# Three chained transformer blocks: values centred instead of head results, an earlier first weight load, an early split of the attended values, 43 gated-linear tiles

### Which function is being tuned?

```python
# retention, 8 heads of 128 value channels: yr is a weighted sum over tokens of the values v
yr = _retention_chunkwise(qh, kh, v, log_gamma)
mu = jnp.mean(yr, axis=-1, keepdims=True)              # over the 128 channels of a head
var = jnp.mean(jnp.square(yr - mu), axis=-1, keepdims=True)
yr = (yr - mu) * lax.rsqrt(var + EPS) * gn_w + gn_b
y_ret = jax.nn.silu(g) * yr
x = _layer_norm(ALPHA * x + concat(y_ssd, y_ret) @ w_out, ...)

# cross-attention, 4 heads of 256 channels
p = jax.nn.softmax(q @ k.T * 256 ** -0.5)
x = _layer_norm(ALPHA * x + (p @ v) @ w_o, ...)

# gated linear unit: 2 x 2752 channels
h = _causal_dwconv(x @ w_up + b_up, conv_w, conv_b)
a, u = jnp.split(h, 2, axis=-1)
x = _layer_norm(ALPHA * x + (jax.nn.silu(a) * u) @ w_down, ...)

# third block: the 4 heads of the matrix memory are normalised in the same way over their 128 channels
```

### What was edited?

It has seven parts. (1) The start is no longer a block of its own: the first slab of `w_xbc` is sent before the tables, the input is sent in two halves with a semaphore each, and TensorE runs 16 products of the ones table while it waits. (2) `w_z` has a lead of 21 slots in place of 14. (3) VectorE subtracts the mean over each head's channels from the values, in retention two heads and one token tile at a time (16 times), in the matrix memory four heads at a time (4 times); the products with ones that took the mean of the results, and the subtraction after them, go, in both blocks. `w_mixu` has a lead of 8. (4) In the attention ScalarE writes the rounded high part of the result directly, VectorE the low part, and the first units of `w_xo` are split there as well. (5) The gated linear has 43 tiles in place of 44: the last 64 channels of both halves share one. (6) The first weights of the third block are rounded ahead of the norm's squares, into another place. (7) `limit` leaves out the tile that no longer exists.

```diff
 def load_start(s, sync):
-    with s.nc.Block() as block: ... (base, params, x, then wait for all)
+    half = DT // 2 * T
+    sync.dma_start(s.base[:], s.I["base"]).then_inc(s.tables_loaded.sem, 16)
+    for dst, src in ((s.par[:], s.I["params"]), (s.xflat[:, 0:half], s.I["x"][:, 0:half])):
+        sync.dma_start(dst, src).then_inc(s.start_loaded.sem, 16)
+    sync.dma_start(s.xflat[:, half:], s.I["x"][:, half:]).then_inc(s.input_loaded.sem, 16)
...
         def _(sync):
+            if parts[0].first == 0:
+                load_static(sync, 0)
             if sync_first:
                 sync_first(sync)
...
+    def warm(pe):
+        pe.wait_ge(s.tables_loaded.sem, s.tables_loaded.at(16))
+        for _ in range(16):
+            pe.matmul(s.ps[7][:, 0:P], s.ones, s.ones, start=True, stop=True)
...
-    ... Beside(20, 1.0, on_pe, on_act, on_dve, lead=14))      # w_z
+    ... Beside(20, 1.0, on_pe, on_act, on_dve, lead=21))
...
+def centre_values(dve, step, values, heads, sums):
+    x = values.rearrange("p (h c) -> p h c", h=heads)
+    step(dve.tensor_reduce(sums, x, AX.X, ALU.add))
+    step(dve.tensor_scalar(sums, sums, -1.0 / P, None, ALU.mult))
+    return dve.tensor_tensor(x, x, sums.unsqueeze(2).broadcast_to([P, heads, P]), ALU.add)
...
 # retention, on_dve
+            j, a = divmod(n, TT)
+            centre_values(dve, step, s.vt[:, a, 2 * j * RET_DV:2 * (j + 1) * RET_DV], 2, s.small[...])
             x.weigh(dve, n)
...
 # mix (beside w_mixu)
-    def mean(pe, h):
-        if h >= 2:
-            pe.wait_ge(cen_ready.sem, cen_ready.at(h - 1))
-        pe.matmul(s.ps[2 + h % 2][:], s.ones, y(h), start=True, stop=True).then_inc(mean_ready.sem, 1)
...
-        for h in range(heads):
-            dve.wait_ge(mean_ready.sem, mean_ready.at(h + 1))
-            dve.scalar_tensor_tensor(y(h), s.ps[2 + h % 2][:], -1.0 / P, y(h), ALU.mult, ALU.add).then_inc(cen_ready.sem, 1)
...
-                   Beside(20, 0.95, on_pe, on_act, on_dve, load_memory))
+                   Beside(20, 0.95, on_pe, on_act, on_dve, load_memory, lead=8))
...
 # attention
+            def low(u):
+                for m in range(units[u].pieces):
+                    o = outs.index((u, m))
+                    dve.wait_ge(s.act_hi.sem, s.act_hi.at(o + 1))
+                    dve.tensor_tensor(attended.lo(o), s.ps[6 + o % 2], attended.hi(o).bitcast(F32), ALU.subtract).then_inc(s.act_lo.sem, 1)
...
-                    act.activation(units[u].out(m), s.ps[6 + o % 2][row:row + units[u].channels, :], ACT.Copy).then_inc(o_done.sem, 1)
+                    act.activation(attended.hi(o), s.ps[6 + o % 2], ACT.Copy).then_inc(s.act_hi.sem, 1)
...
+                if n == 2:
+                    next_high(act)
...
 # gated linear
-        part("w_up", ..., take, after=convolve, side=silu, ...),
+        part("w_up", ..., take, after=convolve, side=silu, limit=UP_TILES, ...),
+        elif t == UP_TILES - 1:          # silu, on ScalarE
+            act.activation(gated[0:UP_REST, t // 2, :], acc[0:UP_REST, 0, :], ACT.Silu, ...)
+            act.activation(acc[0:UP_REST, 1, :], acc[UP_REST:P, 0, :], ACT.Identity, ...)
...
 # the norm ahead of the third block, on_act
+        first_weights()
         act.wait_ge(self.there[0].sem, self.there[1])
...
-        first_weights()
...
 # matrix memory, on_dve; normed.means and normed.centre are removed
         spatial.scale(dve, step)
+        for a in range(TT):
+            centre_values(dve, step, s.mv[:, a, :], memory.HEADS, s.small[...])
         spatial.take(dve)
```

More of the change, by code:

```diff
@@ L36 @@
 D_FF, FF_TILES = 2752, 22
+UP_TILES, UP_REST = 43, 64
 ALPHA = 2.0 ** 0.25
@@ L110, in lay_out @@
     a["w_xq"], a["w_xo"] = slabs(i["w_xq"][0], 256), slabs(i["w_xo"][0], 256)
-    up, pad = i["w_ffn_up"][0], FF_TILES * P - D_FF
+    up = i["w_ffn_up"][0]
     def pairs(v):
-        v = np.pad(v.reshape(-1, 2, D_FF), ((0, 0), (0, 0), (0, pad)))
-        return v.reshape(-1, 2, FF_TILES, P).transpose(0, 2, 1, 3).reshape(v.shape[0], -1)
+        v = v.reshape(-1, 2, D_FF)
+        whole, rest = v[:, :, :(FF_TILES - 1) * P], v[:, :, (FF_TILES - 1) * P:]
+        whole = whole.reshape(-1, 2, FF_TILES - 1, P).transpose(0, 2, 1, 3).reshape(v.shape[0], -1)
+        return np.concatenate([whole, rest.reshape(v.shape[0], -1)], 1)
     a["w_up"] = slabs(pairs(up), 256)
@@ L131, in lay_out @@
         param(f"ln{n}_b", cols(i[f"ln{n}_b"], 8))
-    param("b_up", cols(pairs(np.asarray(i["b_ffn_up"])), 2 * FF_TILES))
+    param("b_up", cols(pairs(np.asarray(i["b_ffn_up"])), UP_TILES))
     for k in range(3):
-        param(f"ffn_conv{k}", cols(pairs(np.asarray(i["ffn_conv_w"][0, k:k + 1])), 2 * FF_TILES))
-    param("ffn_conv_b", cols(pairs(np.asarray(i["ffn_conv_b"])), 2 * FF_TILES))
+        param(f"ffn_conv{k}", cols(pairs(np.asarray(i["ffn_conv_w"][0, k:k + 1])), UP_TILES))
+    param("ffn_conv_b", cols(pairs(np.asarray(i["ffn_conv_b"])), UP_TILES))
     w = i["w_in_2"][0]
@@ L335, in __init__, with part @@
         self.src, self.tiles, self.hi, self.lo, self.made = src, tiles, hi, lo, False
-def part(name, act, evac, tile=P, n=T, tokens=0, by="act", steps=0, block_diag=False, side=None, side_steps=0, side_after=None, written_out=False, pe_before=None, sync_before=None, evac_before=None, after=None, made_by=None, act_at=None, seam=None, low_by="pool", more_room=None):
+def part(name, act, evac, tile=P, n=T, tokens=0, by="act", steps=0, block_diag=False, side=None, side_steps=0, side_after=None, written_out=False, pe_before=None, sync_before=None, evac_before=None, after=None, made_by=None, act_at=None, seam=None, low_by="pool", more_room=None, limit=None):
     p = Names()
     p.after, p.made_by, p.act_at, p.seam, p.low_by, p.more_room = after, made_by, act_at or {}, seam, low_by, more_room
+    p.limit = limit
     p.written_out, p.pe_before, p.sync_before, p.evac_before = written_out, pe_before, sync_before, evac_before
@@ L493, in tiles @@
             for k in ks:
+                if input_there:
+                    input_there(act, k)
                 act.activation(split.hi(k), split.src(k), ACT.Copy).then_inc(s.act_hi.sem, 1)
@@ L510, in _ @@
                 if p.first == 0:
-                    for slab in range(RING):
+                    for slab in range(1, RING):
                         load_static(sync, slab)
@@ L529, in _ @@
         def _(pe):
+            if pe_start:
+                pe_start(pe)
             def token_products(p, j):
@@ L862, in linears_in_a_row @@
             for u in range(p.width // P):
+                if p.limit is not None and j * (p.width // P) + u >= p.limit:
+                    continue
                 for c in range(pieces):
@@ L1603, in store_by_token, with load_start @@
     return evac
[L1606 to L1614, removed]
+def centre_values(dve, step, values, heads, sums):
[3 more added lines that the diff above has]
+    return dve.tensor_tensor(x, x, sums.unsqueeze(2).broadcast_to([P, heads, P]), ALU.add)
+def load_start(s, sync):
+    half = DT // 2 * T
[3 more added lines that the diff above has]
+    sync.dma_start(s.xflat[:, half:], s.I["x"][:, half:]).then_inc(s.input_loaded.sem, 16)
 def conv_tap(dve, dst, src, taps, k, t):
@@ L1704, in rotate, with first_function, input_there @@
             conv(dve, step, 8 + t // 2)
+    def first_function(act):
+        act.wait_ge(s.tables_loaded.sem, s.tables_loaded.at(16))
+        act.activation(s.small[:, 240:241], s.ones[:, 0:1], ACT.Copy)
+    def input_there(act, k):
+        if k == 0:
+            act.wait_ge(s.start_loaded.sem, s.start_loaded.at(32))
+        if k == DT // 2:
+            act.wait_ge(s.input_loaded.sem, s.input_loaded.at(16))
+    def warm(pe):
+        pe.wait_ge(s.tables_loaded.sem, s.tables_loaded.at(16))
+        for _ in range(16):
+            pe.matmul(s.ps[7][:, 0:P], s.ones, s.ones, start=True, stop=True)
     linears(s, [
@@ L1710, in first_projection @@
         part("w_v", x, store_by_token(s.vt, TT), tokens=TT, pe_before=partners, side=rotate, evac_before=silu_beside),
-    ], sync_last=load_rope, pool_end=next_low)
+    ], act_start=first_function, sync_first=lambda sync: load_start(s, sync), sync_last=load_rope, pool_end=next_low, pe_start=warm, input_there=input_there)
     s.loaded.passed(16)
+    s.tables_loaded.passed(16)
+    s.start_loaded.passed(32)
+    s.input_loaded.passed(16)
     turned_ready.passed(8)
@@ L1922, in on_dve @@
         x.take_heads(dve, x.PAIRS - 1)
-    linears_beside(s, [part("w_z", s.x_split, store(lambda t: s.sz[:, t, :]))], Beside(20, 1.0, on_pe, on_act, on_dve, lead=14))
+    linears_beside(s, [part("w_z", s.x_split, store(lambda t: s.sz[:, t, :]))], Beside(20, 1.0, on_pe, on_act, on_dve, lead=21))
     x.passed()
@@ L2112, in on_pe @@
     def on_pe(pe):
-        mean(pe, 0)
-        mean(pe, 1)
         yield
         for h in range(heads):
-            if h + 2 < heads:
-                mean(pe, h + 2)
             variance(pe, h)
@@ L2174, in mix @@
```

(66 more changed lines are left out.)

15 lines of the change are left out of this document (6 added, 9 removed).

### What did one profiled run look like?

How to read it: one execution, slowest core, us unless ns; L and a number is a source line. 1 busy time by engine, 2 the same in 40 slices (tenths; PEclk the granted TensorE clock), 3 DMA queues, 4 the chain that set the end, 5 groups by cost and what they waited for, 6 DMA issues and landing times. The chain is left out here.

```text
span 3964.0 us, 39319 instructions
## 1 busy us (share of the span) xinstructions
PE 3597.8 (91%) x14302; PEld 2392.3 (60%) x14302; DVE 2288.0 (58%) x4204; ACT 1494.0 (38%) x3078; POOL 1249.5 (32%) x843
## 2 busy tenths in 40 slices
PE   7989998999999999999777777778779999999999
PEld 6855686788778778643232232232338676678887
DVE  3774443666846373577776777777752864263161
ACT  1233244443232453244444444445443553333231
POOL 0012252454410014233333333333332222243443
PEclk9999999999999999999999999999999999999999
DMA  3212131224712222599999999999972111122222
GB/s 114 90 43 76 63 128 54 85 96 163 288 64 96 89 95 96 231 421 421 420 409 421 421 406 421 421 398 421 421 318 101 49 66 57 64 85 93 88 98 82
DMA packets 113533, 790.37 MB, mean 199 GB/s; under 512 B 13056, under 2 KB 13248, under 8 KB 21824
## 3 DMA queue, kind: packets, MB, share of 16 engines
q0 software_dynamic: 73728, 536.90, 32.7%
q1 hardware_dynamic: 39616, 250.97, 17.6%
HBM read 785.73 MB, written 2.10 MB: 199 GB/s over the span
## 5 line engine op out<-in xcount | busy, mean ns | idle before, releaser
L3056 PE MATMUL bank<-arena 128*128 128x512 f32 x1984 | 962.6, 612 | 246.3 <-ACT arena L3111 225.9
L3056 PEld LDWEIGHTS bank<-arena 128*128 128x128 f32 x1984 | 348.1, 191 | 826.2 <-issue 805.5
L986 PE MATMUL bank<-rounded,weights_hi 128*128 128x512 f32 (+1 forms) x2064 | 801.3, 388 | 28.1 <-DVE rounded L1086 12.9
L3159 DVE SCALAR_TENSOR_TENSOR arena<-arena,bank 128x1024 f32<-128x1024 f32 x512 | 624.9, 1221 | 344.8 <-DMA arena<-in_experts,arena 342.4
L925 POOL TENSOR_TENSOR weights_lo<-weight_ring,weights_hi 128x1024 fp32r<-128x1024 f32 (+3 forms) x222 | 518.6, 2337 | 944.5 <-ACT weights_hi L1014 944.4
L987 PE MATMUL bank<-rounded,weights_hi 128*128 128x512 f32 (+1 forms) x2064 | 795.7, 386 | 0.0
L988 PE MATMUL bank<-rounded,weights_lo 128*128 128x512 f32 (+1 forms) x2064 | 795.7, 386 | 0.0
L3146 POOL DMA_INDIRECT arena<-in_experts,arena x512 | 482.2, 942 | 852.6 <-PE bank L3056 708.2
L1014 ACT ACTIVATE weights_hi<-weight_ring 128x1024 fp32r<-128x1024 f32 (+3 forms) x274 | 273.6, 998 | 725.5 <-PE bank L988 723.7
L986 PEld LDWEIGHTS bank<-rounded,weights_hi 128*128 128x128 f32 x2064 | 388.9, 188 | 114.3 <-issue 19.6
L988 PEld LDWEIGHTS bank<-rounded,weights_lo 128*128 128x128 f32 x2064 | 389.0, 188 | 78.7
(11 more groups left out here) (458 smaller groups left out, 4573.4 us busy)
## 6 DMA issues: line engine op xcount, KB each, us to landing
arena<-in_w_ada SPq DMA_DIRECT2D x48, 512.0 KB, 8.4
weight_ring<-in_w_up SPq DMA_DIRECT2D x22, 1024.0 KB, 4.9
weight_ring<-in_w_down SPq DMA_DIRECT2D x8, 1408.0 KB, 6.1
weight_ring<-in_w_ga SPq DMA_DIRECT2D x8, 1024.0 KB, 4.8
weight_ring<-in_w_gb SPq DMA_DIRECT2D x8, 1024.0 KB, 4.8
weight_ring<-in_w_q SPq DMA_DIRECT2D x8, 1024.0 KB, 9.3
arena<-in_experts,arena POOLq DMA_INDIRECT x512, 15.2
weight_ring<-in_w_mlp1a SPq DMA_DIRECT2D x8, 1024.0 KB, 4.8
```

The costliest lines, as they stand in the source:

```text
L986: pe.matmul(out, hi[:, k - k0, :], x.hi(k), start=first, stop=False)
L3056: mm = pe.matmul(total[:, half * T:(half + 1) * T], diag[:, j, :], rows[:, j, D + half * T:D + (half + 1) * T], start=i % SLOTS == 0, stop ...
L3159: dve.scalar_tensor_tensor(row, row, 1.0, tokens(i // SLOTS), ALU.mult, ALU.mult, accum_out=dots[:, i:i + 1]).then_inc(s.dotted.sem, 1)
```

### What were the times without the change?

| | |
|---|---|
| time before, median of 3 runs | 3969.73 us (3965.84 to 3977.27) |
| profiled execution, its own time | 3965.87 us |
| its span | 3964.0 us |
| TensorE matmuls busy | 3597.8 us, 91% |
| VectorE busy | 2288.0 us, 58% |
| ScalarE busy | 1494.0 us, 38% |
| GpSimd busy | 1249.5 us, 32% |
| granted TensorE clock, mean | 0.991 |

### What was expected?

TensorE, busy for 91% of the span, was taken as the bound. Terms of -8, -10, -3.5, -5.5, -3 and +2 us sum to -28 us: 3942 us, range 3929 to 3955 us.

### Faster or slower?

Run time stayed within half a per cent, down by 0.33%.

| | before | after |
|---|---|---|
| median | 3968.23 us (7 runs, 3965.84 to 3977.27) | 3954.70 us (7 runs, 3951.98 to 3961.05) |
| ratio of the runs | 1 | 0.9967, 95% interval 0.9956 to 0.9978 |
| span of the profiled execution | 3964.0 us | 3952.9 us |
| TensorE matmuls busy | 3597.8 us | 3593.7 us |
| VectorE busy | 2288.0 us | 2300.0 us |

The kernel became 13.5 us faster (3968.23 less 3954.70) where 28 us were forecast, and the time lies at the upper end of the stated range. To find where the rest went, take an instruction that stands unchanged in both programs and subtract its two starts; each step of the difference belongs to the stage between two such instructions.

What follows compares the result with a forecast made beforehand.

Steps and rivals of the forecast that it cites:

- Centring: New VectorE centrings, 16 us in retention and 6 us for four wide ones; about 2 us reach TensorE: +2 us.
- The prediction's own rival: Centrings ahead of the scores' weighting stall TensorE, 22 us in all; start and attention lose their gain; near 3977 us.
- Beside `w_mixu`: Stage of `w_mixu`: the means' 16 instructions, about 6 us, and the 3.78 us wait for centred heads go: -10 us.
- Attention: End of attention: 5.56 us before the first `w_xo` product shrink to about 2, less some weight rounding inside: -3.5 us.
- Start: Kernel start: weights sent first, half the input suffices, first product near 13 us, faster clock from warming products: -8 us.
- The gated linear: Gated linear: one tile fewer, 8 x 3 products that start 0.23 us apart: -5.5 us.
- The longer lead of `w_z`: Together with the matrix memory's removed means and the third block's earlier rounding: about -3 us.

### Why was the prediction wrong?

The main cause of the outcome: the change brought most of what was forecast from it, and about half of that was given back by four groups of VectorE instructions that stand in the wrong place of its queue. Centring the matrix memory's values fills 8 us ahead of four copies for which TensorE waits; with these four centrings alone put where VectorE is idle, the kernel took 3944.45 us against 3957.94 us of the change on the same chip, ratios to the kernel before of 0.9939 (0.9925 to 0.9952) and 0.9971 (0.9958 to 0.9983). The kernel before took 3968.61 us there, so the gain is 24.2 us with them moved and 10.7 us without. Of the 13.5 us between the two, the wait and the slow products behind it make up 5.2 to 6.6 us in the traces; what the rest is stays open.

- **Centring, forecast at +2 us: the step that failed.** The prediction said that VectorE has idle time between the scores, so that of some 22 us of new work only about 2 us reach TensorE. In the trace of the change 10.0 us did, 5.2 in the third block and 4.8 in retention. The prediction's own rival, that the centrings stall TensorE, had the kind of loss right, but put it at 22 us and in front of retention's scores alone. The step looked at how much idle time VectorE has and not at where the work stands in its queue, and only at retention's scores. In the third block the centrings of the matrix memory were queued behind the spatial gate's scaling and ahead of its copies, just where VectorE is not idle; 16.1 us of idle time lay unused some instructions earlier. The copies came 6.4 us later behind their products, TensorE waited 3.52 us, and its next 32 products took 5.19 us in place of 3.73. In three traces with the centrings there this stage lost 5.2 to 6.6 us, in four traces without them there 0.0. With the centring left out altogether the kernel took 3942.76 us, with it put early in both places 3942.48 us: where the work is early, no cost of it can be measured (the intervals of these two ratios reach about 6 us to either side).
- **Retention's centring** looks the same in the traces. The first one stands behind a wait for a table, so it starts when the table lands, after 5.03 us in which VectorE is idle. The retention stage lost 4.8 and 3.2 us in two traces of the change and 0.3 us in the trace without centring. Putting the first four ahead of the wait as well still left 3.2 us in the trace, and no measured time changed beyond the memory's part: the ratio was 0.9938 so, 0.9942 with no centring at all, and 0.9939 with the memory's moved alone. What this stage costs in the median stays open.
- **Beside `w_mixu`, forecast at -10 us, came to -6.3.** The products of the means went; they had taken more than the 6 us of the forecast, 8.2 us in the trace of the kernel before (1.48 us for the first two, 2.01 for the third, 0.95 for each of the other five). But the first two had only filled a wait that is still there: ahead of the linear TensorE idled 1.86 us and then spent 1.48 us on means, and now idles for 3.33 us until the linear's input is rounded. The wait of 3.78 us for the centred heads went as forecast, and two new ones for ScalarE's squares of the heads, of 1.47 and 1.52 us, lay behind it. The linear's first nine products ran at half speed, 0.43 us apart, at a granted clock of 0.83 from 379 to 389 us.
- **Attention, forecast at -3.5 us, came to -0.3.** The wait ahead of `w_xo` shrank from 5.56 to 2.07 us as said. Inside the attention TensorE's waits for the softmax division grew from 2.4 to 8.5 us. The forecast allowed for the price of rounding the next weights inside the attention; what it left out is that VectorE's divisions stand in its queue behind the low parts, which themselves wait for products, and that one division took 2.05 us in place of 0.35 beside GpSimd's subtractions for those weights. So from the attention's first product to the first of `w_xo` it became 44.91 us, where it had been 43.20. With the low parts one step later the waits fell to 5.9 us and this stretch to 43.21 us, and the kernel's time did not change measurably.
- **Start, forecast at -8 us, came to -9.4**: first product at 12.78 us, forecast near 13, and the next ones 0.23 us apart, where they had been 0.43 us apart up to 24.3 us.
- **The gated linear, forecast at -5.5 us:** its last tile was taken 22.7 us ahead of the kernel before, where the stage had begun 17.2 us ahead, which is the 5.5 us; 1.2 us were lost again on the way into `w_down`, where TensorE waited 1.84 us for the low part of its weights, in place of 0.45.
- **The longer lead of `w_z`, part of a -3 us term:** the stage beside `w_z` gave 5.7 us in one trace of the change and 4.0 us in the other, more than the whole term. The memory's removed means were in that term too, and the memory's stage gave 1.8 and 3.5 us. No run has either of them alone, nor the earlier rounding, which was the third part.
- **Not forecast:** 3.8 us lost between the gated linear and the third block's gate. Of these, 2.2 us are one place in the third block where TensorE's pause before its small products was 1.67 us in place of 1.00 and the products behind it ran at half speed for some 3 us. The second trace of the change lost only 0.6 us between the same two instructions, so this is a matter of one execution and not shown to come from the change. The same holds for 3.2 us lost behind the memory, where the second trace gained 0.2 us.

The kernel with the memory's centring put early came within 3 us of the forecast of 3942 us, but partly by chance: the start and the lead gave more than was said, the attention and the `w_mixu` stage less.

### What carries over to other kernels?

Work given to an engine with idle time is free only at the place in its queue where the idle time lies. Follow that queue back from the next instruction that the bounding engine waits for, and put the new work ahead of an earlier wait, as soon as its own inputs are there. A removed wait may uncover the next one behind it, so look up what else the engine needed at that moment before the whole wait is counted as gain.

### What did the runs show of the hardware?

A scaling of 128 x 4 elements on VectorE took 2.03 us, where three others of its kind took 0.17: it started at 3284.00 us, inside a subtraction of GpSimd from 3283.63 to 3286.01 us, and ended with it. In retention an addition of 128 x 256 with both inputs in SBUF took 2.65 us in place of 0.43, from 307.56 us on, over a subtraction of GpSimd from 307.53 to 309.93 us. In the attention a division of 128 x 256 took 2.05 us in place of 0.35, from 608.39 us on, over a subtraction from 607.95 to 610.29 us. The reductions of the same centrings never grew, 0.40 to 0.42 us each for 256 columns, also where they ran inside a subtraction. The Trainium skill, page "SBUF — State Buffer", section "Who interferes with whom", says that VectorE shares one of its two pairs of ports with GpSimd, that `tensor_scalar` can enter a mode that uses both pairs, where whoever issues first holds the shared one for its whole instruction, that `tensor_tensor` with both inputs in SBUF contends with GpSimd's reads, and that on trn2 `tensor_reduce` never contends. These traces agree, with 1.9, 2.2 and 1.7 us of delay.

The pause of 3.52 us in the third block was followed by slower products (32 in 5.19 us, not 3.73), the granted clock of 20 us around it being 0.91 and 0.83 in two traces of the change; the pause of 2.07 us ahead of `w_xo` was followed by products at full speed, 0.23 us apart, at a clock of 1.00. In the run with the attention's low parts one step later the same pause was followed by products 0.43 us apart from 643.50 to 646.48 us, at a clock of 0.83 from 640 to 650 us, so the length of a pause alone did not decide it here.
